# Weight pieces stored in DRAM in the order in which they are loaded, 16 KB in a row per partition

**Profile.** One profiled execution on the slowest core, in us unless ns is written; L12 is line 12 of the kernel. 1 busy time (PEld: TensorE's weight loads), 2 busy tenths in 40 slices (PEclk: granted clock), 3 DMA queues, 4 the chain that ended last, 5 costly groups with the idle time before them and its releaser, 6 DMA issues.

```text
span 339.6 us, 4853 instructions; the slowest of 8 cores (331.9 to 339.6 us)
## 1 busy us (share of the span) xinstructions
PE 247.7 (73%) x1565; PEld 125.0 (37%) x1565; DVE 171.8 (51%) x290; ACT 133.7 (39%) x213; POOL 83.2 (25%) x106
## 2 busy tenths in 40 slices
PE   0032546699988999988959999796757998795190
PEld 0000113557435444543434444332433544443130
DVE  0005070365276243743998685624685355745644
ACT  0235300233642155453824355222751756834211
POOL 8400000000000113322594546315231302302301
PEclk9999995579997999997978999967999599879587
DMA  6999999999500096500840664869009903204203
GB/s 74 244 210 237 149 149 148 154 181 235 177 0 2 2 121 73 85 31 34 129 59 32 77 166 50 112 144 166 2 1 120 129 2 129 121 4 137 111 0 124
DMA packets 27413, 34.99 MB, mean 103 GB/s; under 512 B 4533, under 2 KB 20856, under 8 KB 27386
## 3 DMA queue, kind: packets, MB, share of 16 engines
q0 software_dynamic: 19744, 17.33, 39.4%
q1 hardware_dynamic: 7644, 17.35, 16.4%
HBM read 46.23 MB, written 5.77 MB: 153 GB/s over the span
## 4 chain that ended last, share of the span: by engine, by line
PE 48%; DVE 18%; DMA 14%; issue 9%; POOL 5%; ACT 4%; DVEq 1%; POOLq 0%; ACTq 0%
PE psb L494 46%; DMA arena<-wmod 14%; DVE arena L1184 2%; DVE arena L1166 2%; PE psb L746 2%; POOL arena L1279 2%; DVE arena L1182 2%; DVE arena L963 1%; DVE arena L1145 1%; DVE arena L1095 1%; DVE arena L1157 1%; DVE arena L1209 1%; DVE arena L1160 1%; ACT arena L921 1%; POOL arena L1256 1%
## 5 line engine op out<-in xcount | busy, mean ns | idle before, releaser
L494 PE MATMUL psb<-arena 128*128 128x512 bf16 (+10 forms) x1309 | 229.3, 337 | 75.2 <-ACT arena L776 33.1
L494 PEld LDWEIGHTS psb<-arena 128*128 128x128 bf16 (+5 forms) x1309 | 108.7, 109 | 189.3 <-issue 122.5
L912 ACT ACTIVATE arena<-psb 128x1024 bf16<-128x1024 f32 x32 | 32.1, 1030 | 17.6 <-PE psb L494 17.4
L938 DVE TENSOR_TENSOR arena<-arena 128x2048 f32<-128x2048 f32 x6 | 13.5, 2288 | 40.9 <-ACT arena L786 40.9
L1222 POOL DMA_DIRECT2D arena<-win x6 | 5.4, 910 | 112.1 <-PE psb L494 112.1
L746 PE MATMUL psb<-arena 128*128 128x129 bf16 x256 | 22.1, 236 | 7.8 <-ACT arena L912 4.8
L746 PEld LDWEIGHTS psb<-arena 128*128 128x128 bf16 x256 | 16.6, 105 | 15.8 <-issue 15.8
L1269 POOL TENSOR_TENSOR arena<-arena 128x512 f32<-128x512 f32 x12 | 16.1, 1343 | 22.8 <-DVE arena L1069 22.8
L1249 POOL TENSOR_TENSOR arena<-arena 128x512 bf16<-128x512 f32 (+1 forms) x12 | 13.7, 1157 | 26.1 <-DVE arena L1050 26.1
L776 ACT ACTIVATE arena<-arena 128x2048 bf16<-128x2048 f32 x6 | 11.4, 1909 | 15.2 <-DMA arena<-xT 15.2
L793 ACT ACTIVATE arena<-arena 128x512 bf16<-128x512 f32 x9 | 6.6, 801 | 25.5 <-DVE arena L955 23.4
(11 more groups left out here) (102 smaller groups left out, 222.3 us busy)
## 6 DMA issues: line engine op xcount, KB each, us to landing
arena<-win POOLq DMA_DIRECT2D x7, 1024.0 KB, 52.9
arena<-wmod POOLq DMA_DIRECT2D x6, 1024.0 KB, 27.1
arena<-xT SPq DMA_DIRECT2D x6, 1024.0 KB, 19.4
arena<-xtm SPq DMA_DIRECT2D x6, 512.0 KB, 3.6
arena<-wout POOLq DMA_DIRECT2D x2, 1024.0 KB, 13.7
yp<-arena SPq DMA_DIRECT2D x4, 512.0 KB, 2.9
ndk<-arena SPq DMA_DIRECT2D x4, 256.0 KB, 3.1
ndv<-arena SPq DMA_DIRECT2D x4, 256.0 KB, 5.0
```

The source lines that it names most:

```text
L494: return nc.tensor.matmul(out, lhsT=lhsT, rhs=rhs, start=start, stop=stop)
L912: a.activation(out=E[n % 4], in_=psb2(it), func=AF.Exp, scale=SCALE_ATT).then_inc(EV[it][0], 1)
L938: v.tensor_tensor(out=x_, in0=x_, in1=rstd[b % 2].unsqueeze(1).to_broadcast([128, 4, 512]), op=ALU.mult).then_inc(sem("xn"), 1)
```

**Old kernel.**

- median of 3 runs: 340.72 us
- the profiled execution's time: 340.62 us
- its span, slowest core: 339.6 us
- spans of the 8 cores: 331.9 to 339.6 us
- TensorE matmul busy: 247.7 us (73%)
- VectorE / ScalarE / GpSimd busy: 171.8 / 133.7 / 83.2 us
- DMA packets: 27413, 34.99 MB
- DMA packets under 512 B / 2 KB / 8 KB: 4533 / 20856 / 27386
- HBM read / written: 46.23 MB / 5.77 MB

**Reference program.**

```python
m = einsum('d,de->e', silu(cvec), w_mod) + b_mod        # w_mod 1024 x 3072: shift, scale, gate
h = rmsnorm(x, norm_gain) * (1 + scale) + shift         # 1536 tokens of a core x 1024
p = einsum('ld,dp->lp', h, w_in)                        # w_in 1024 x 3616
o_gla  = gla_bidirectional(gq, gk, gv, g_f, g_b, ...)   # gated linear attention, 4 heads
o_diff = diff_attention(dq, dk, dv, lam)                # differential attention, 4 heads
o = concat(rmsnorm(o_gla), rmsnorm(o_diff)) * silu(gate)
x = x + gt * einsum('lm,md->ld', o, w_out)              # w_out 1024 x 1024
y = rmsnorm(x, final_gain)
```

**Patch.** The host lays each weight piece out in the order of its place in SBUF, so that the 4,096 numbers of a partition (16 KB in float32) are contiguous in DRAM. Before, a partition's share was eight rows of 2 KB out of the full matrix. The first input weights (512 columns) and the low-rank part (32 columns) become one transfer with 17 KB for each partition; before they were two, the second with runs of 32 numbers in SBUF. The order of the issues, the buffers, and the compute stay as they were.

```diff
-    wmod_d = din("wmod", [D, 3 * D])
+    wmod_d = din("wmod", [6, 128, 8 * 512])
-    win_d = din("win", [D, PROJ])
-    wout_d = din("wout", [D, D])
-    wlr_d = din("wlr", [128, 8 * 32])
+    wab_d = din("wab", [128, 8 * 544])
+    win_d = din("win", [6, 128, 8 * 512])
+    wout_d = din("wout", [2, 128, 8 * 512])
...
-                c0 = job[1] if job[0] == "win" else job[1] * 512
-                src = win_d if job[0] == "win" else wmod_d
-                p.dma_start(out=buf, in_=src[:, c0:c0 + 512].rearrange("(k p) n -> p k n", p=128)).then_inc(s, 16)
+                src = win_d[i] if job[0] == "win" else wmod_d[job[1]]
+                p.dma_start(out=buf, in_=src.rearrange("p (k n) -> p k n", k=8)).then_inc(s, 16)
...
             for nb in range(4):
-                wview = wmod_d[:, nb * 512:(nb + 1) * 512].rearrange("(k p) n -> p k n", p=128)
-                p.dma_start(out=wmb[nb], in_=wview).then_inc(sem("d_wm%d" % nb), 16)
-            p.dma_start(out=wAB[:, :, 0:512], in_=win_d[:, 0:512].rearrange("(k p) n -> p k n", p=128)).then_inc(sem("d_wAB"), 16)
-            p.dma_start(out=wAB[:, :, 512:544], in_=wlr_d.rearrange("p (k n) -> p k n", k=8)).then_inc(sem("d_wAB"), 16)
+                p.dma_start(out=wmb[nb], in_=wmod_d[nb].rearrange("p (k n) -> p k n", k=8)).then_inc(sem("d_wm%d" % nb), 16)
+            p.dma_start(out=wAB, in_=wab_d.rearrange("p (k n) -> p k n", k=8)).then_inc(sem("d_wAB"), 16)
...
+    def pieces(w, starts):
+
+        return f(np.stack([w[:, c:c + 512].reshape(8, 128, 512).transpose(1, 0, 2).reshape(128, 8 * 512) for c in starts], axis=0))
```

More of the change, by code:

```diff
@@ L549, in pe @@
                 elif k == "gq":
-                    P.wait_ge(sem("d_wAB"), 32)
+                    P.wait_ge(sem("d_wAB"), 16)
                     fm(it, wAB, it[1] * 128, OWN[it[2]:it[2] + 1])
                 elif k == "ab":
-                    P.wait_ge(sem("d_wAB"), 32)
+                    P.wait_ge(sem("d_wAB"), 16)
                     tm(it, wAB, 256, 288, it[1])
@@ L1302, in pool @@
                         p.dma_start(out=woutb[:, :, nb * 512:(nb + 1) * 512],
-                                    in_=wout_d[:, nb * 512:(nb + 1) * 512].rearrange("(k p) n -> p k n", p=128)).then_inc(sem("d_wout"), 16)
+                                    in_=wout_d[nb].rearrange("p (k n) -> p k n", k=8)).then_inc(sem("d_wout"), 16)
         def sp():
@@ L1428, in make_in_maps @@
     hgain = np.concatenate([f(gla_head_gain)[0], f(diff_head_gain)[0]])
+    def pieces(w, starts):
+        return f(np.stack([w[:, c:c + 512].reshape(8, 128, 512).transpose(1, 0, 2).reshape(128, 8 * 512) for c in starts], axis=0))
     shared = {
         "gainT": f(f(norm_gain)[0].reshape(8, 128).T),
-        "wmod": f(w_mod)[0], "bmod": f(b_mod)[0], "win": f(w_in)[0], "wout": f(w_out)[0],
-        "wlr": f(f(w_in)[0][:, 1024:1056].reshape(8, 128, 32).transpose(1, 0, 2).reshape(128, 256)),
+        "wmod": pieces(f(w_mod)[0], range(0, 3 * D, 512)), "bmod": f(b_mod)[0], "win": pieces(f(w_in)[0], (512, 1056, 1568, 2592, 2080, 3104)),
+        "wout": pieces(f(w_out)[0], (0, 512)),
+        "wab": f(np.concatenate([f(w_in)[0][:, 0:512], f(w_in)[0][:, 1024:1056]], axis=1).reshape(8, 128, 544).transpose(1, 0, 2).reshape(128, 8 * 544)),
         "walpha": f(wal), "walphao": f(walo), "dlam": f(diff_lambda)[0].reshape(256), "hgain": f(hgain), "fgain": f(final_gain),
```

**After the run.** New time over old: 1.0865, so slower.

The kernel became slower: 371.03 us (median of 4 runs, 369.15 to 372.84) against 340.98 us before; the ratio is 1.0865, 95% interval 1.0761 to 1.0969. The profiled execution's slowest core has a span of 368.8 us, before 339.6 us; all eight cores lie between 360.4 and 368.8 us.

A forecast was written before the change was run, and what follows sets the result against it. The prediction took the ramp to be bound by the fourth modulation-weight transfer, which TensorE's projections wait behind, then mostly TensorE after 68 us. Its sum was 340.7 - 8 = 333 us, range 327 to 349.

The forecast's parts named there:

- so they do not take the place of the weights unless they are delayed: In the ramp: activations land by 36.65 us, statistics done at about 47 us, so they add nothing to the forecast.
- The rival: In the ramp: 16 KB pieces crowd activation rows to about a ninth; TensorE starts some 8 us later, 349 us; slower 0.30.
- 15 to 20% more rate: Weight loads in the ramp: longer rows spare a fixed cost per packet, so the fourth modulation piece lands 7 to 9 us earlier.
- the predicted 8 us: Ramp: the gain from the fourth modulation piece landing earlier, taken off 340.7 us.
- a bound by the memory bandwidth that the cores share: Loads in the ramp: if shared memory bandwidth is the bound, nothing moves; within half a per cent 0.13.
- The path: Ramp: projections start at 68.02 us behind the fourth modulation piece, ending at 53.0 us; later weight loads lie off it.

**Why the prediction was wrong.**

**The main cause.** The prediction was 333 us, faster; the kernel took 371.03 us. In the ramp, the stretch up to the first projections, GpSimd's queue loads weights while SyncE's loads the activations, and the weights' runs of 16 KB took the 16 DMA engines away from the activations' runs of 2 KB. The last half block of activations landed at 75.3 us in place of 36.65 us, the projections started at 95.53 us in place of 68.02 us, and the span grew by 29.2 us. With the new place in DRAM kept and the runs cut back to 2 KB, the kernel was as before (ratio 1.0012, 0.9952 to 1.0073); with the weights left long and the activations made as long, it was no longer slower than before either (0.9851, 0.9723 to 0.998).

**The step that failed: "so they do not take the place of the weights unless they are delayed".** With this step the prediction kept the activations out of its sum. It read their landing, 36.65 us, from a trace in which both queues moved runs of 2 KB, and carried it over to one in which they did not. That landing was itself a result of equal shares: 4.2 MB of activations came in that time, and two weight pieces (the second landed at 37.2 us), also 4.2 MB. After the change the last half landed at 75.3 us. By about 64 us, seven of the eight weight pieces that are issued at the start and the constants were in, 15.5 MB as read, and of the activations some 2.2 MB (two halves and, by estimate, the beginning of the third): 7 to 1. With activations in runs of 8 KB it was 9.05 MB to 4.19 MB by 50.4 us, 2.2 to 1. The ratios of the runs' lengths are 8 to 1 and 2 to 1.

The Trainium skill states in "DMA: Bandwidth & Descriptors", section "Queues, rings and completion order", that a DMA engine goes round robin between the queues that have work, a whole packet of descriptors from one before it turns to the next. The trace agrees in that a turn is not counted in bytes: 7 to 1 and 2.2 to 1, above. How many descriptors make a turn no run here shows.

**The rival had the mechanism and a wrong price.** The prediction named crowding as its way to the other side: both blocks landed at 62 to 69 us, the projections some 8 us later than before, 349 us. It gave this too little weight and too low a price, in two terms. First, the landing was 75.3 us. The prediction does not show how it came to 69 us. All eight first weight pieces, the constants and both blocks are 21.8 MB as read; counted from the first issue at 2.9 us, landing at 69 us would take 330 GB/s, and the run moved them at some 300 GB/s. That all eight pieces count, and not only the four of the modulation, another run shows: with those four alone made long, the last half landed at 57.5 us and the kernel took 351.35 us. Second, and larger, the rival allowed some 7 us from the last landing to the projections, 69 to 76 us, and it was 20.2 us, from 75.3 to 95.53 us. TensorE's order is fixed, and the modulation products stand in it behind the sums of the second block. Their weights lay ready from 40.6 us on, and yet TensorE did the last sums, all four products, the transposes and, with the other engines, the scaling behind the last half. Before the change the sums and three of the four products were done while the fourth piece was still loading.

Against that stood a small gain: the 32 transposes took 3.98 us, at a granted clock of 0.91 from 88.0 to 92.2 us, before 6.95 us, at 0.50 from 57.6 to 64.6 us. The two levels are 1.00, which is 2.4 GHz, and 0.50, which is 1.2 GHz. Before the change the clock had fallen at about 52 us, while TensorE waited for the fourth piece; after it, at about 91.4 us, within the transposes.

**The gain was mis-sized too.** The prediction took 15 to 20% more rate from loads with longer rows elsewhere in the kernel. A weight piece loaded after the ramp did gain that, and more: its fastest landing went from 10.4 to 7.9 us after issue. In the ramp the rate up to the fourth modulation piece went from 264 GB/s (13.2 MB in 50 us) to 278 GB/s with weights and activations alike in runs of 16 KB, about 5%, and the piece came 2.6 us sooner, not 7 to 9. So even without the crowding the predicted 8 us were not there on that path. That kernel took 336.67 us, some 5 us less than the kernel before, and on the core compared here more of its sooner start came from the higher clock in the transposes (2.9 us) than from the load. The prediction had also named a bound by the memory bandwidth that the cores share, with which nothing moves. The small rise of the rate would fit it, but why the longer runs give less there was not tried.

**What was right.** The path was read rightly: the ramp ends with the start of the projections, and what happens there goes to the end nearly whole: 27.5 us of later start make 29.2 us of span. The two slowest cores compared here are not the same one; as means over all eight cores the start is 29.4 us later and the span 28.5 us longer. That the later loads lie off the path also held, for after the change no wait on weights came up among TensorE's waits.

**What to carry to other kernels.**

Where two DMA queues are full at the same time, the length of a run is also a priority: whoever lengthens the runs of one queue slows down the other, and the one that is needed first has to have runs as long. Issuing it ahead of the other is a second way, which no run here tried. Before a landing time is carried over to a changed kernel, ask which shares made it. And look at what the waiting engine does, in its program order, behind the transfer that is going to be late: work that was hidden under the old last transfer is exposed behind the new one.

**What the runs showed of the hardware.**

- The bytes that two queues move at the same time stand nearly as the lengths of their runs: 7 to 1 for 16 KB against 2 KB, 2.2 to 1 for 16 KB against 8 KB.
- A gap of 256 bytes behind each run of 2 KB is enough to cut a transfer back to runs of 2 KB: GpSimd's queue then has 18704 packets, with the gapless layout 7056.
- SyncE, whose queue was crowded out, was also held at its issues: four issues of activations took 30.95 us beside weights in runs of 16 KB, before 8.98 us.
- GpSimd is quicker with long runs: one issue of a modulation piece takes 560 ns, with runs of 2 KB 917 ns.
